# Four token tiles of a decoder trunk: from TensorE transposes in the mixer to a reload and VectorE transposes in the next down projection

**Profiler page.** How to read it: one execution, slowest core, us unless ns; L and a number is a source line. 1 busy time by engine, 2 the same in 40 slices (tenths; PEclk the granted TensorE clock), 3 DMA queues, 4 the chain that set the end, 5 groups by cost and what they waited for, 6 DMA issues and landing times.

```text
span 1185.5 us, 20094 instructions; the slowest of 8 cores (1183.3 to 1185.5 us)
## 1 busy us (share of the span) xinstructions
PE 1169.1 (99%) x7035; PEld 634.9 (54%) x7080; DVE 622.1 (52%) x938; ACT 222.4 (19%) x423; POOL 194.8 (16%) x310
## 2 busy tenths in 40 slices
PE   8999999999999999999999999999999999999997
PEld 4544444455555666554455555544444466666443
DVE  2213218876555565718877556565737722222366
ACT  3211110021222235310022122323200012112000
POOL 0111112211200024212111010123213200000121
PEclk9999999999999999999999999999999999999999
DMA  8799887747987579996567667579997666441032
GB/s 283 113 198 153 141 151 184 191 121 123 165 128 111 130 124 196 181 184 155 157 153 117 110 107 126 120 138 192 174 196 191 204 111 137 72 74 35 31 103 105
DMA packets 83762, 168.50 MB, mean 142 GB/s; under 512 B 9744, under 2 KB 39632, under 8 KB 82368
## 3 DMA queue, kind: packets, MB, share of 16 engines
q0 software_dynamic: 29504, 78.16, 44.1%
q1 hardware_dynamic: 54160, 89.06, 25.8%
HBM read 212.17 MB, written 33.95 MB: 208 GB/s over the span
## 4 chain that ended last, share of the span: by engine, by line
PE 92%; DMA 3%; DVE 3%; issue 1%; POOL 1%; SPq 0%; ACT 0%; DVEq 0%; POOLq 0%; ACTq 0%
PE ps L587 51%; PE ps L651 21%; PE ps L751 11%; PE ps L1034 5%; PE ps L869 1%; DMA sb_RW<-xta 1%; PE ps L669 1%; DMA sb_xb<-x2s 1%; DMA xscr<-sb_tq 1%; DVE sb_RW L813 1%; PE ps L1003 1%; PE ps L975 1%; PE ps L657 0%; PE ps L435 0%; DVE sb_xr L476 0%
## 5 line engine op out<-in xcount | busy, mean ns | idle before, releaser
L587 PE MATMUL ps<-sb_xB,sb_ring 128*128 128x352 bf16 (+1 forms) x2112 | 319.6, 310 | 0.0
L587 PE MATMUL ps<-sb_xA,sb_ring 128*128 128x512 bf16 (+1 forms) x1472 | 310.8, 370 | 1.4 <-ACT sb_xA L1229 0.8
L594 DVE TENSOR_TENSOR sb_hT<-sb_sg,ps 128x352 bf16<-128x352 f32 (+3 forms) x224 | 129.5, 579 | 335.7 <-PE ps L587 326.9
L651 PE MATMUL ps<-sb_RW,sb_hT 128*128 128x512 bf16 x1333 | 293.3, 379 | 2.1 <-issue 0.3
L587 PEld LDWEIGHTS ps<-sb_xB,sb_ring 128*128 128x128 bf16 x2112 | 205.9, 98 | 106.9 <-issue 1.1
L592 ACT ACTIVATE sb_sg<-ps 128x352 f32<-128x352 f32 (+3 forms) x224 | 113.9, 509 | 620.4 <-PE ps L587 507.9
L587 PEld LDWEIGHTS ps<-sb_xA,sb_ring 128*128 128x128 bf16 x1472 | 143.2, 98 | 158.8 <-issue 4.1
L651 PEld LDWEIGHTS ps<-sb_RW,sb_hT 128*128 128x128 bf16 x1364 | 133.0, 98 | 160.7 <-issue 1.1
L373 POOL DMA_DIRECT2D sb_ring<-wgu x84 | 46.6, 554 | 452.9 <-PE ps L587 400.6
L484 POOL TENSOR_SCALAR sb_mv<-sb_mv 128x1 f32<-128x1 f32 (+1 forms) x50 | 44.8, 896 | 336.3 <-DVE sb_mv L482 329.1
L476 DVE SCALAR_TENSOR_TENSOR sb_xr<-sb_xr,ps 128x1024 f32<-128x1024 f32 x47 | 57.2, 1217 | 71.1 <-PE ps L651 56.8
(11 more groups left out here) (103 smaller groups left out, 604.3 us busy)
## 6 DMA issues: line engine op xcount, KB each, us to landing
sb_ring<-wgu POOLq DMA_DIRECT2D x84, 512.0 KB, 8.3
sb_RW<-wd POOLq DMA_DIRECT2D x33, 512.0 KB, 12.4
sb_wring<-win POOLq DMA_DIRECT2D x40, 256.0 KB, 5.6
sb_RW<-uscr SPq DMA_DIRECT2D x128, 67.0 KB, 5.7
sb_xr<-xp SPq DMA_DIRECT2D x16, 512.0 KB, 6.1
x1s<-sb_xr SPq DMA_DIRECT2D x16, 512.0 KB, 3.8
sb_xr<-x1s SPq DMA_DIRECT2D x16, 512.0 KB, 9.8
x2s<-sb_xr SPq DMA_DIRECT2D x16, 512.0 KB, 8.2
```

The costliest lines, as they stand in the source:

```text
L587: ins = e.matmul(bank(bk, n), lhsT=ring[:, s, c:c + 128], rhs=xcol(k, tok0, n), start=(k == 0), stop=(k == KC - 1))
L594: P.op("dve", lambda e: e.tensor_tensor(out=hT[:, f, l0:l0 + n], in0=sg[:, q, :n], in1=bank(bu, n), op=ALU.mult), reads=[("sg", q)] + pst( ...
L651: ins = e.matmul(ps[:n, (yb + h) * 512:(yb + h + 1) * 512], lhsT=hT[:, f, l0:l0 + n], rhs=wd[:, f, h * 512:(h + 1) * 512], start=(f == 0), ...
```

**Starting point.**

| What | Value |
|---|---|
| Median of 3 runs | 1187.24 us (1186.46 to 1187.46) |
| Profiled execution, its own time | 1187.04 us |
| Its span on the slowest core | 1185.5 us (cores: 1183.3 to 1185.5) |
| TensorE matmul busy | 1169.1 us, 99% of the span |
| VectorE busy | 622.1 us, 52% |
| ScalarE busy | 222.4 us, 19% |
| Chain that ended last | PE 92%, DMA 3%, DVE 3% |

**Task.**

```python
def trunk_layer(x, ...):
    x = layer_norm(ALPHA * x + 0.5 * swiglu(x, f1_wg, f1_wu, f1_wd), ln_f1_g, ln_f1_b)
    m, new_a, new_b = token_mixers(x, ctx_a, ctx_b, w_in, b_in, ..., w_o, b_o)
    x = layer_norm(ALPHA * x + m, ln_mix_g, ln_mix_b)
    x = layer_norm(ALPHA * x + 0.5 * swiglu(x, f2_wg, f2_wu, f2_wd), ln_f2_g, ln_f2_b)
    return x, new_a, new_b

def swiglu(x, w_gate, w_up, w_down):          # 1024 -> 2816 -> 1024
    return (jax.nn.silu(x @ w_gate) * (x @ w_up)) @ w_down
```

**Change tried.** The first unit's four `x2` tiles (0 to 3) are no longer cast and transposed in the mixer. At the mixer's end the four slots of the weight ring `wring`, which till now got the next four `win` chunks there, get these four tiles back from device memory as bf16. VectorE transposes two of them in the first step of `down(0, 1)` and one in the norm of each of its second and third tiles; each freed slot then gets its `win` chunk. Two loads of `wgu` chunks move from the end of the up half into `down(0, 1)`, and the four loads of `wo` are spread wider in the mixer.

```diff
-        def up_items(which, b, hooks=None):
+        def up_items(which, b, hooks=None, hold=0):
...
                         if last:
-                            fetch_wgu(base + f + NSLOT)
+                            if f < NFC - hold:
+                                fetch_wgu(base + f + NSLOT)
...
                 for k in at(i, 5, True):
-                    if b == 0:
+                    if u == 1:
                         xpose(tl[k], xbs[k], ((3, 3, 3, 7), (3, 6, 3, 7))[par][k])
                 for k in at(i, 4, True):
-                    if b == 0:
+                    if u == 1:
                         xbs[k] = cast_xb(tl[k], xslot[k])
...
-                if b == 0 and i in (6, 8, 10, 12):
-                    side.append((lambda i=i: load_wo(i // 2 - 3), 0.0))
+                if b == 0 and i in (6, 12, 18, 24):
+                    side.append((lambda i=i: load_wo(i // 6 - 1), 0.0))
...
                 def refill():
-                    wstate["lim"] = 40
-                    for _ in range(NWIN):
-                        fetch_win()
+                    for j in range(4):
+                        P.op("pool", lambda e, j=j: e.dma_start(out=wring[:, j, :], in_=spill(1, j)),
+                             reads=[("x2", j)], writes=[("wring", j)], dma="wring%d" % j)
                 side.append((refill, 0.0))
...
-        merge(up_items(0, 1), mixer(0, 0, pend, 3.0, 1.0, 1.0))
+        merge(up_items(0, 1, hold=2), mixer(0, 0, pend, 3.0, 1.0, 1.0))
         load_ln(0)
-        pend = down(0, 1, 2.0 * ALPHA, 4.0 * EPS, False, npar=2)
+        wstate["lim"] = 40
+
+        def refill():
+            fetch_wgu(2 * NFC - 2 + NSLOT)
+            fetch_wgu(2 * NFC - 1 + NSLOT)
+
+        def again0(j):
+            xmove(j, j, wring, "wring")
+            fetch_win()
+        aux = {0: [lambda: [again0(j) for j in range(2)]], 1: [refill, lambda: queued.append(lambda: again0(2))],
+               2: [lambda: queued.append(lambda: again0(3))]}
+        pend = down(0, 1, 2.0 * ALPHA, 4.0 * EPS, False, npar=2, aux=aux)
```

**Effect.** The kernel needs nearly the same time, 0.49% more.

The kernel takes 1193.11 us (median of 5 runs, the lowest 1191.85) against 1186.46 us before in the same comparison; the ratio is 1.0049 with a 95% interval of 1.0035 to 1.0063, so it is slower by about half a per cent. Ratios here leave disturbed runs out; medians are of all runs. The profiled execution took 1193.85 us, with a span of 1192.3 us on its slowest core, number 7; the eight cores' spans run from 1184.2 to 1192.3 us, where before they lay between 1183.3 and 1185.5 us.

A forecast was written before the change was run, and what follows sets the result against it. The prediction took TensorE, busy 99% of the span, to bound the kernel. Transposes leaving it saved 2.4 us and its wait at tile 14 added 1.4 us, so 1.0 us less: 1186.2 us, range 1183.6 to 1189.4 us.

The forecast's parts named there:

- The saving: On TensorE: four tiles of eight transposes leave, 32 at 0.074 us each, so 2.4 us less.
- The first two VectorE transposes: In VectorE's 15.9 us of waiting during the first two down tiles: 1.24 us each, free if the reload has landed.
- The delay at tile 12: VectorE's read of tile 12's sums comes about 2.2 us later, near 577.8 us, from 2.5 us of transposes in norms.
- the slack of 1.3 us: Between the read of tile 12's sums, ended at 575.57 us, and tile 14's matmuls in that bank pair, from 576.85 us.
- the prediction's sum: 2.4 us off TensorE, 1.4 us on for its wait at tile 14: 1.0 us less, 1186.2 us.
- slow case: Gather lands 4 us late, tile 14's wait grows to 5 us, next mixer costs TensorE another us: 1190.8 us.

**Why the prediction was wrong.**

It forecast 1186.2 us, no change that counts; measured were 1193.1 us, outside its range of 1183.6 to 1189.4 us and slower by 0.35 to 0.63%.

**The main cause.** In the down projection behind the mixer, VectorE transposed two of the reloaded tiles in the norms of the second and third down tiles, and each transpose brings four write-outs to device memory and a landing to the SP queue. They stood there ahead of the gather of the sample tile's 16 rows, a small transfer that VectorE needs for that tile's norm, which comes before its read of tile 12's sums. VectorE spent 2.4 us on the two transposes, waited 1.1 to 2.1 us on four cores for a write-out to free a buffer, and stood 1.4 to 3.1 us for the late gather. So it read tile 12's sums 60.5 to 63.8 us after the down projection's start instead of 56.5 to 57.5 us, and tile 14's matmuls, which write to the PSUM banks that tile 12's sums stand in, waited for it. Including the wait for the sample tile's norm just ahead, TensorE stood 1.8 to 5.1 us, and on six of the eight cores its granted clock was then at half for a while, which made the last two down tiles up to 2.8 us longer. With the two transposes and the two ring loads that follow them moved behind the gather, and nothing else altered, that read came at 56.5 to 57.8 us, the wait and the dip were gone on all cores, and the ratio to the kernel before fell from 1.0049 to 1.0004.

**The saving, right.** Thirty-two TensorE transposes were put at 2.4 us. Their group fell from 5.9 to 3.5 us.

**The first two VectorE transposes, right.** They were said to cost nothing while the first two down tiles accumulate. On the slowest core they stood at 521.5 and 524.6 us, ahead of the first norm at 533.7 us. But there was no room for more of them: with all four in that step the third waited 8.7 to 10.7 us for a free buffer, and the kernel took 1196.3 us.

**The delay at tile 12, the step that failed.** The prediction named the place, the slack of 1.3 us and the gather, but priced the two transposes in the norms at VectorE's own 2.5 us, of which about 2.2 us would arrive at tile 12. Arriving were 3.1 to 5.5 us on seven cores and 7.1 us on the slowest (63.8 against 56.7 us). On the slowest the gather was issued 7.6 us late: about 3.3 us because the third tile's transposes began late (1.2 us of an extra transpose and 2.1 us of waiting for a buffer), 2.7 us because eight write-outs were issued in 5.75 us where four had taken 3.04 us, and the rest on the second landing, which waits for its write-outs. The split was tested, with one execution each. With the transposes on VectorE but without their write-outs and landings the read came at 58.5 to 59.7 us on four cores, about what had been reckoned, and TensorE waited at most 1.0 us there; on the other four, which had waited for a weight chunk in the mixer (below), it came at 60.3 to 61.7 us. With the write-outs and landings but without the transposes it came at 60.1 to 63.5 us. The two parts overlap and do not add up, but either way the queue was the larger term: the prediction's sum held 0.4 us of TensorE's waiting for it, and only its slow case, 1190.8 us, let the gather land 4 us late.

The Trainium skill says on the page "DMA: Bandwidth & Descriptors", in the section on the anatomy of one DMA, that DMA engines do not wait on semaphores and any such wait happens on the issuing sequencer before dispatch. The trace agrees: on the slowest core the landing of the second of the two tiles was issued only at 567.11 us, after its last write-out was down at 567.04 us, and the gather behind it at 567.58 us.

**The clock, left out.** The sum priced a wait of TensorE at its length. On the slowest core the waits of 2.89 and 2.17 us were followed by windows with a granted clock of 0.64 and 0.50, and the last two down tiles took 21.99 instead of 19.17 us. By the end of the down projection a wait of 5.1 us had thus cost 7.9 us. On two cores, with 1.9 and 2.5 us of waits, the clock stayed whole; on one with 1.8 us it fell. But those two waited 1.3 us for VectorE in the next mixer, where the cores with a dip waited 0.2 us at most, and from tile 14's first matmul to the end they took no less (608.6 and 608.9 us, the cores with a dip 608.8 to 608.9 us, the slowest 610.1 us). So little of a dip of 1.4 to 1.7 us reached the time, and of the slowest core's 2.8 us some 1.2 us did: VectorE was late by then, and without the dip TensorE would have waited for it, as on those two cores.

**The moved `wo` loads, overlooked.** The prediction did not price them at all. One of them now stood in the mixer just ahead of a `win` weight chunk on the GpSimd queue, and TensorE waited 1.7 to 1.8 us for that chunk on four cores. With the loads put back the wait was at most 0.5 us; the ratio, 1.0039 instead of 1.0049, is lower by about 1 us, which is not clear of noise. It is probably a large part of what kept the kernel from being faster when the two transposes were moved: there the cores without that wait took 1181.6 to 1182.5 us, under any core's 1183.3 us before, and the four with it 1184.8 to 1187.2 us. The wait itself was 1.6 to 1.9 us of that gap; another 0.6 to 1.5 us these cores were behind already at 297 us. In that run VectorE also came late into the next mixer, where TensorE waited 0.7 to 1.3 us for it and, on the slowest core, another 1.3 us.

**What stays open.** The two held-back `wgu` loads may have a part too: with them back in place the kernel took 1191.0 us, ratio 1.0027, while the write-outs' median landing fell only from 4.8 to 6.5 us to 3.6 to 5.9 us and the waits around tile 14 were 1.4 to 4.2 us. How much of that is traffic and how much chance between cores was not separated. Traffic has some part: with the two transposes' write-outs left out, the other write-outs still took 3.2 to 4.2 us against 1.8 to 2.6 us before the change. Nor was the gain from putting back the `wo` loads and moving the two transposes together shown: that kernel was not run.

**What to carry to other kernels.**

A transpose on VectorE that ends in a round trip through memory is priced by its chain: buffer, write-outs, the queue that issues them, and the landing. Ask what else stands in that queue in program order behind it, above all a small transfer that an engine waits for. When the time is that of the slowest of eight cores, a wait that only half of them have can be paid in full. A wait of TensorE may be followed by the lower clock; what that costs shows only behind it, where the next engine is late anyway.

**What the runs showed of the hardware.**

- Issuing a DMA takes queue time that adds up: on core 7 four write-outs of 64 KB held the SP queue for 1.7 to 1.8 us in most places and for 3.0 us ahead of the gather before the change, and eight for 5.75 us there after it. Single ones stand out: the last of those eight took 2.45 us, its neighbours 0.3 to 0.5 us.
- The write-outs' median time to landing on core 7 was 1.8 us before and 5.6 us after the change (eight cores: 1.8 to 2.6 us and 4.8 to 6.5 us, from 535 to 572 us); the DMA engines' busy share on core 7 in the two windows from 546 to 558 us was 0.64 and 0.47 before and 1.01 and 1.04 after.
- The wait in the mixer fell on exactly one core of each pair 0-1, 2-3, 4-5, 6-7 in every profiled run with the moved `wo` loads, but on other cores from run to run: 0, 2, 4, 7 in one and 1, 3, 5, 6 in another. In all 24 cases it was the core that was behind its partner at 297 us already, by 0.3 to 2.0 us. The Trainium skill says on the page "HBM Reference", in the section on specifications, that the two cores of a domain share its bandwidth. The pairs agree with that; no run here had one core of a pair idle.
